# Reordering VectorE, ScalarE and TensorE work where a block turns from the mixer to the feed-forward part

## What was changed

It changes nominal times only; every instruction, operand and wait stays. In `half_norm_pe` the two products with ones of half 0 go from 0.8 to 0.1 after `half_at`, and those of half 1 from -1.6 and -0.9 to 0.6 and 0.7; this is so where `part` is 1, which is the turn to the feed-forward part. The step between the norm's blocks of half 0 goes from 2.1 to 2.6 there, on VectorE and ScalarE. The split of the third up tile goes from 12 to 2 after the start of the first pair. The dot products for the `mod` of layer 1 start 2.2 tiles after the pair's start, not 4 units after it, and come every 0.95 tile; those of the last layer likewise, every 1.5 tiles and not every 1.6.

```diff
     q += [(0, j, gla_at(0, 0) + 20 + 5.4 * (j - 16)) for j in range(16, 48)]
-    q += [(1, j, mlp_at(0, j) + 4) for j in range(48)]
+    q += [(1, j, mlp_at(0, 2.2 + 0.95 * j)) for j in range(48)]
     q += [(3, j, mlp_at(0, 48 + j) + 8) for j in range(8)]
-    q += [(2, j, mlp_at(1, 1.6 * j) + 4) for j in range(24)]
+    q += [(2, j, mlp_at(1, 2.2 + 1.5 * j)) for j in range(24)]
...
             if key[0] == "up" and key[2] < 3:
-                return (wout_half_at(key[1], 0, 6) + 0.6, wout_half_at(key[1], 1, 2) + 0.5, first_at(key[1], 1) + 12)[key[2]]
+                return (wout_half_at(key[1], 0, 6) + 0.6, wout_half_at(key[1], 1, 2) + 0.5, first_at(key[1], 1) + 2.0)[key[2]]
...
                 for i, (rows, ready) in enumerate(sums_of(l, part, hf)):
-                    yield at + (0.7 * i - 1.6 if hf else 0.8 + 0.1 * i)
+                    yield at + (0.6 if hf and part else 0.7 * i - 1.6 if hf else 0.1 if part else 0.8) + 0.1 * i
...
         def block_step(part, hf):
 
-            return 1.5 if hf else 2.1 if part else 3.0
+            return 1.5 if hf else 2.6 if part else 3.0
```

## The program it belongs to

```python
for l in range(DEPTH):                                   # DEPTH = 2, x is (1, 1024, 1024) float32
    mod = (cond @ w_ada[l] + b_ada[l])[:, None, :]
    shift_a, scale_a, gate_a, shift_f, scale_f, gate_f = jnp.split(mod, N_MOD, axis=-1)
    h = rms_norm(x) * (1.0 + scale_a) + shift_a
    mix = hybrid_mixer(h, ...)                           # ends in mixed @ w_out[l]
    x = x + gate_a * mix
    h = rms_norm(x) * (1.0 + scale_f) + shift_f
    x = x + gate_f * (jnp.square(jax.nn.relu(h @ w_mlp_up[l])) @ w_mlp_down[l])
```

## The kernel as it stood

| what | before |
|---|---|
| time, median of 3 runs | 4161.74 us (4158.9 to 4163.22) |
| the profiled execution's own time | 4161.56 us |
| its span | 4159.8 us |
| PE busy | 4037.3 us, 97% |
| DVE busy | 2216.9 us, 53% |
| ACT busy | 1476.8 us, 36% |
| mean granted TensorE clock | 0.992 |
| chain that ended last | PE 83%, DVE 10%, ACT 3%, issue 2%, DMA 1% |

### Its profile

One profiled execution on the slowest core, in us unless ns is written; L12 is line 12 of the kernel. 1 busy time (PEld: TensorE's weight loads), 2 busy tenths in 40 slices (PEclk: granted clock), 3 DMA queues, 4 the chain that ended last, 5 costly groups with the idle time before them and its releaser, 6 DMA issues.

```text
span 4159.8 us, 47446 instructions
## 1 busy us (share of the span) xinstructions
PE 4037.3 (97%) x18830; PEld 3091.3 (74%) x18830; DVE 2216.9 (53%) x3450; ACT 1476.8 (36%) x2416; POOL 102.4 (2%) x162
## 2 busy tenths in 40 slices
PE   8999999999999999999999999999999999999997
PEld 5677656788888877665788888877777777887785
DVE  7777565634344556466633333554455463646756
ACT  4433554412122333445422121343434343324533
POOL 2000000000000000000000000000000000000000
PEclk9999999999999999999999999999999999999998
DMA  6533200232333221200122211231111111116541
GB/s 233 190 97 112 89 6 27 65 101 91 96 97 91 86 87 31 89 16 16 46 81 76 81 56 46 66 121 38 44 46 44 44 41 62 45 58 224 178 172 56
DMA packets 97461, 337.93 MB, mean 81 GB/s; under 512 B 10776, under 2 KB 11832, under 8 KB 96090
## 3 DMA queue, kind: packets, MB, share of 16 engines
q1 hardware_dynamic: 77514, 258.87, 18.9%
q0 software_dynamic: 19728, 76.03, 5.7%
HBM read 300.25 MB, written 34.60 MB: 80 GB/s over the span
## 4 chain that ended last, share of the span: by engine, by line
PE 83%; DVE 10%; ACT 3%; issue 2%; DMA 1%; SPq 0%; DVEq 0%; POOL 0%; ACTq 0%
PE PS L1300 34%; PE PS L1282 19%; PE PS L2369 4%; PE PS L2234 3%; PE PS L3432 2%; PE PS L3495 2%; PE PS L1682 1%; PE PS L1265 1%; PE PS L2826 1%; PE PS L1961 1%; PE PS L1955 1%; PE PS L2147 1%; PE PS L2853 1%; PE PS L2839 1%; PE PS L3199 1%
## 5 line engine op out<-in xcount | busy, mean ns | idle before, releaser
L638 ACT ACTIVATE WH<-raw 128x1024 fp32r<-128x1024 f32 x314 | 330.6, 1053 | 683.7 <-PE PS L1300 454.1
L1282 PE MATMUL PS<-hi,WH 128*128 128x512 f32 x1248 | 526.2, 422 | 1.4 <-ACT vf L1390 1.1
L1300 PE MATMUL PS<-hi,WH 128*128 128x512 f32 x1312 | 514.9, 392 | 2.9 <-DVE lo L1139 2.2
L1300 PE MATMUL PS<-lo,WH 128*128 128x512 f32 x1312 | 516.0, 393 | 0.0
L1300 PE MATMUL PS<-hi,WL 128*128 128x512 f32 x1312 | 511.8, 390 | 0.0
L1282 PE MATMUL PS<-hi,WL 128*128 128x512 f32 x1248 | 492.5, 395 | 0.0
L1282 PE MATMUL PS<-lo,WH 128*128 128x512 f32 x1248 | 489.8, 392 | 0.0
L649 DVE TENSOR_TENSOR WL<-raw,WH 128x1024 fp32r<-128x1024 f32 x274 | 335.0, 1222 | 142.2 <-ACT WH L638 141.9
L1300 PE MATMUL PS<-al,WH 128*128 128x512 f32 x768 | 302.6, 394 | 0.0
L1300 PE MATMUL PS<-ah,WH 128*128 128x512 f32 x768 | 301.5, 393 | 0.0
L1300 PE MATMUL PS<-ah,WL 128*128 128x512 f32 x768 | 298.0, 388 | 0.0
(11 more groups left out here) (478 smaller groups left out, 6988.2 us busy)
## 6 DMA issues: line engine op xcount, KB each, us to landing
adab<-in_w_ada POOLq DMA_DIRECT2D x120, 512.0 KB, 4.6
raw<-in_win SPq DMA_DIRECT2D x104, 512.0 KB, 3.6
raw<-in_down SPq DMA_DIRECT2D x80, 512.0 KB, 3.6
raw<-in_up SPq DMA_DIRECT2D x64, 512.0 KB, 3.6
raw<-in_dft SPq DMA_DIRECT2D x24, 512.0 KB, 3.8
sp_x<-X SPq DMA_DIRECT2D x24, 512.0 KB, 5.7
X<-sp_x SPq DMA_DIRECT2D x24, 512.0 KB, 5.5
raw<-in_wout SPq DMA_DIRECT2D x24, 512.0 KB, 3.7
```

The costliest lines, as they stand in the source:

```text
L638: act.activation(PLACES[PLACE[j]][0], raw[:, j % 2, :], ACT.Copy).then_inc(*W_HI.next(j))
L1282: mm = pe.matmul(bank[b + hf], w[:, k, :], r[:, k, HALF[hf]], start=k == 0 and w is wh and r is hi, stop=k == 7 and w is wl)
L1300: mm = pe.matmul(bank[b + hf], w[:, k, :], r[:, k, HALF[hf]], start=k == 0 and w is wh and r is hi, stop=k == 7 and w is wl)
```

## Measured

Run time stayed within half a per cent, down by 0.32%.

| what | before | after |
|---|---|---|
| time, median of 8 runs each, side by side | 4160.85 us (4158.46 to 4163.22) | 4146.72 us (4143.9 to 4151.11) |
| ratio after to before, with its 95% interval | | 0.9968 (0.9959 to 0.9977) |
| the profiled execution's own time | 4161.56 us | 4143.9 us |
| its span | 4159.8 us | 4141.7 us |
| PE busy | 4037.3 us, 97% | 4029.7 us, 97% |

The kernel became 14.1 us faster. The interval stands for 10 to 17 us.

A forecast was written before the change was run, and what follows sets the result against it. TensorE bounds the kernel at both turns, which lose 5.9 + 2 x 1.4 + 2.4 = 11.1 us; less 1.8 us of waits kept, 9.3 us gained gives 4152.4 us, range 4147.0 to 4159.5 us.

The forecast's parts named there:

- The wait at the sum products: TensorE at both turns: half 1's sum products wait 2.9 us for the squares, 5.9 us in all; this should go.
- The slow stretch: TensorE after the stall at each turn: part ran at 1.2 GHz, costing at least 1.4 us; should go with the stall.
- 0.9 us of waits a turn would stay: TensorE at each turn: half 1's norm makes blocks barely fast enough, so 0.9 us of waits remain, 1.8 us in all.
- Dots and a split out of half 1's norm: VectorE at the turns: half 1's norm starts earlier, without a dot and a split inside; `lo` waits were 2.4 us.
- Moved dots would find slack elsewhere: Outside the turns: the moved dot products should find slack; no size given.
- The way to the other side: Each turn: TensorE waits longer for half 0's last norm blocks, clock low longer, 5 us more, 4172 us; chance slower 0.06.

## Review

### Why the prediction was right, and where its sizes were off

The forecast was 4152.4 us, 9.3 us gained; measured were 4146.72 us and, beside the kernel before, 14.1 us gained (10 to 17 us by the interval). The direction, the place and the mechanism were right. The gain was larger than forecast, and the median lies 0.3 us under the low end of the range (4147.0 us). The two turns gained 11.9 us; the other 2.2 us lie inside the interval, and nothing in the prediction argued for them.

**The main cause.** At both turns to the feed-forward part TensorE used to stand still while the squares of half 1 were finished, then ran slowly, then waited again for blocks of the norm. With the products later and the squares earlier the stall went, and the slow stretch with it; with a dot product and a split out of half 1's norm most of the waits for its blocks went too. From the start of the first pair of up tiles to the next tile, the trace has 30.79 us and 29.62 us before (layers 0 and 1) and 24.26 us and 24.22 us after: 11.9 us, with the rest of the feed-forward part unchanged to 0.01 us in 684.6 us. Of the 11.9 us, waits that the profile lists make 5.9 + 2.4 - 0.4 = 7.9 us and the slow stretches, by the estimate below, 3.4 us; the remaining 0.6 us fits small gaps around the waits that the list leaves out.

**The wait at the sum products, 2.9 us a turn, would go: right.** The prediction named two causes that would add up: three more blocks of matmuls ahead of the products (2.1 us) and squares that end earlier by VectorE's new order (1.4 us). Measured at layer 0, counted from the pair's start, the last square ended at 5.05 us before and at 3.42 us after, 1.6 us earlier. Both parts of the argument for it are there: with only the norm's step changed it ended 0.93 us earlier, and with only the sum products moved, half 0's three matmuls earlier among them, 0.70 us earlier. Either change alone takes away more than half of the long wait: with only the step changed, it fell from 2.9 to 1.3 us; with only the products moved, to 0.15 us, with 0.20 us at the second. Both are needed for none at all.

**The slow stretch would go with the wait: right, and under-sized.** The prediction took at least 1.4 us a turn, with each sum product at its row's full duration of 1.02 us. Matmuls overlap, though: at full clock the first product started 0.85 us ahead of the second, and two products and one matmul took 1.95 us after the change, so two products and four matmuls take, by estimate, 1.95 + 3 x 0.23 = 2.64 us. They took 4.39 and 4.31 us before. The slow stretches thus cost 1.7 us each, 0.6 us more for both than the 2.8 us of the sum. No slow stretch is left in either turn: the granted clock of the pair's stretch went from 0.94 to 1.00.

**0.9 us of waits a turn would stay: this term failed.** 0.22 us a turn stayed. The reasoning behind it was that half 1's norm makes blocks barely as fast as TensorE takes them, and that the weight split ahead of half 0's last `lo` would cost something. The trace shows the first part, as one wait of 0.22 us. The second cost nothing: the last `lo` ended 0.3 us ahead of its use. The kept 1.8 us became 0.4 us, 1.4 us of the 2.6 us by which the sum (9.3 us) fell short of the two turns (11.9 us); the slow stretches are 0.6 us of it, and the small gaps that went with the waits, which were not counted, the remaining 0.6 us.

**Dots and a split out of half 1's norm: right.** With only these put back among its blocks, the two stretches took 26.22 and 25.12 us, 2.9 us more together, through waits of about 0.8 us, two in layer 0 and one in layer 1. And with only the sum products moved, waits for `lo` grew from 2.4 to 3.9 us: a TensorE that comes earlier needs its blocks earlier.

**Moved dots would find slack elsewhere: right.** From the end of layer 0's pair stretch to the next layer's first projections TensorE took 684.64 us before and 684.63 us after, and from the end of layer 1's to the corresponding place 686.65 us in both.

**The way to the other side, longer waits for half 0's last blocks (4172 us): did not occur.** TensorE waited for none of them. A near relative of it is real, though. With the norm's step alone put back to its old value, the stretches rose to 26.99 and 27.04 us. This was not the step as such: it had let ScalarE's copy of one weight tile slip behind the norm's Square, while VectorE's half of that split still stood ahead of the norm's refinement, and VectorE waited 4.22 us for it with the refinement ready 2.1 us before it started. With that copy ahead of the Ln again and nothing else changed, the stretches were 24.92 and 24.95 us. By the Trainium skill, page "TensorE: Matmul & The Clock Gate", section "Architectural detail: the array is 16× 32×32, not 1× 128×128", the queues of ScalarE and VectorE are strict first in, first out; the trace agrees, with those 2.1 us.

**The gains do not add.** The step alone gives 7.8 us, part of it because it also moves a dot product out of half 1's norm (waits for `lo` fell from 2.4 to 0.8 us); the sum products alone give 5.0 us. Either one takes more than half of the wait and all of the slow stretch. Taken out of the whole change, the sum products' move is worth 2.9 us, the dots and the split 2.9 us, and the step 1.4 us with the copy kept in its place.

**What is left open.** The whole kernel gained 14.1 us by the medians, the two turns 11.9 us. The difference lies inside the interval. The two profiled executions differ by 7.3 us ahead of the first pair, mostly in work that the change does not touch, where the granted clock was 0.98 in the one and 0.99 in the other. Some of that is the same stall with another outcome: ahead of layer 0's output projection TensorE waited 1.97 us in both executions, and the granted clock behind it was 0.50 before and 1.00 after. Whether the change has any part in that was not tested; single executions of the other kernels start the pair anywhere from 744.91 to 753.18 us, and one whose work up to there has the same order on TensorE as the kernel after starts it at 753.18 us.

### What to carry to other kernels

Where one engine bounds a kernel and has a fixed order, move the product that depends on the longest chain behind as much independent work as its consumer's slack allows, and put the operations that feed it ahead of those that nobody waits for yet. Shortening a stall enough that the clock stays up pays twice: here the 2.9 us stall also cost 1.7 us of slow work behind it. A stall of 1.97 us elsewhere was followed by a low clock in one execution and not in another, so a stall that is only somewhat shorter is not yet safe. After moving one engine's instruction, compare both halves of every operation that two engines share: an engine with a strict order can be held by a side job whose first half slipped on the other engine.

### What the runs showed of the hardware

An idle time of 2.92 us in layer 0 and 2.93 us in layer 1, on a TensorE that was otherwise busy, was followed by a stretch at 1.2 GHz, worth 1.7 us each (granted clock 0.50 from 757.60 to 760.90 us and from 2041.00 to 2044.30 us). In two other kernels a wait of 1.32 us, with another of 0.16 us behind it, was followed by none at layer 0: the granted clock was 1.00 in the 4 and 5 us around it. In the changed kernel and in its six variants, none of which stalls for longer than 1.32 us there, the granted clock is 1.00 from the first pair's start to the next tile, at both turns. The length of the stall does not settle it alone. A wait of 1.97 us at line 2132 was followed by a granted clock of 0.50 in the execution before the change (702.90 to 706.30 us) and of 1.00 in the one after it (696.80 to 700.20 us), with the same work on both sides; the runs leave open what decides. By the Trainium skill, page "TensorE: Matmul & The Clock Gate", section "Part 1: The HAM clock gate (the "warmup" mystery)", the clock has only the two levels of 1.2 and 2.4 GHz. The trace agrees: the windows inside the slow stretches have 0.50, and the mean of 0.61 over 2040 to 2044 us is a mix of 0.50 and 1.00.
